# Expert gates and diagonals on ScalarE, routing in three pieces, and a deferred sum, in a product-key expert layer

**Trace summary.** How to read it: one execution, slowest core, us unless ns; L and a number is a source line. 1 busy time by engine, 2 the same in 40 slices (tenths; PEclk the granted TensorE clock), 3 DMA queues, 4 the chain that set the end, 5 groups by cost and what they waited for, 6 DMA issues and landing times.

```text
span 1948.1 us, 18739 instructions
## 1 busy us (share of the span) xinstructions
PE 1573.2 (81%) x4844; PEld 896.2 (46%) x4844; DVE 1389.6 (71%) x3352; ACT 413.4 (21%) x817; POOL 796.5 (41%) x618
## 2 busy tenths in 40 slices
PE   5989999987888895888888887776766777767787
PEld 4867888783444452444445443332222233323332
DVE  4179944347888768777777787776776777777777
ACT  3333333322444211111111111111111111111111
POOL 2432444414333645554444443343433344443342
PEclk9999999988999997999989997888888888888889
DMA  3221322379989886999999999998989899999998
GB/s 116 88 75 65 97 88 96 123 268 375 375 327 355 334 341 248 366 372 372 382 374 385 384 384 403 373 386 340 387 358 380 351 382 383 373 384 386 368 386 344
DMA packets 94141, 602.63 MB, mean 309 GB/s; under 512 B 10352, under 2 KB 12784, under 8 KB 28528
## 3 DMA queue, kind: packets, MB, share of 16 engines
q0 software_dynamic: 73728, 536.90, 68.8%
q1 hardware_dynamic: 20336, 64.88, 9.5%
HBM read 599.65 MB, written 2.10 MB: 309 GB/s over the span
## 4 chain that ended last, share of the span: by engine, by line
PE 31%; DVE 27%; issue 25%; POOL 7%; DMA 6%; ACT 3%; DVEq 1%; POOLq 0%; SPq 0%
PE banks L729 26%; DVE arena L1408 10%; POOL w_lo L1003 5%; DMA arena<-in_uv,eidx 5%; DVE ireg L1417 3%; POOL arena L1060 2%; ACT kiT L972 1%; PE banks L661 1%; DVE tokmaj L1408 1%; DVE maskreg L1408 1%; PE banks L490 1%; PE banks L491 1%; PE banks L492 1%; DVE ireg L1377 1%; DVE kiT L1380 1%
## 5 line engine op out<-in xcount | busy, mean ns | idle before, releaser
L729 PE MATMUL banks<-arena,ireg 128*128 128x512 f32 x2048 | 1017.0, 655 | 312.4 <-DVE ireg L1417 312.3
L1060 POOL DMA_INDIRECT arena<-in_uv,eidx x512 | 562.6, 1099 | 767.7 <-PE banks L729 631.1
L729 PEld LDWEIGHTS banks<-arena,ireg 128*128 128x128 f32 x2048 | 422.1, 211 | 878.9 <-issue 535.4
L1408 DVE CUSTOM_DVE_ANT_0 arena<-arena,tokmaj 128x1024 f32<-128x1024 f32 x288 | 341.1, 1220 | 18.0 <-issue 14.8
L972 ACT ACTIVATE kiT<-kiT 128x2 f32<-128x2 f32 (+1 forms) x258 | 52.5, 203 | 1110.5 <-DVE kiT L1408 1110.5
L1003 POOL TENSOR_TENSOR w_lo<-arena,w_hi 128x1024 fp32r<-128x1024 f32 x61 | 148.3, 2432 | 237.2 <-ACT w_hi L757 237.2
L1417 DVE TENSOR_SCALAR ireg<-cst,kiT 128x128 f32<-128x128 f32 x512 | 177.8, 405 | 93.3 <-ACT kiT L972 87.7
L1435 DVE TENSOR_TENSOR arena<-banks,arena 128x1024 f32<-128x1024 f32 x32 | 39.2, 1225 | 170.7 <-PE banks L729 170.7
L490 PE MATMUL banks<-x_hi,w_hi 128*128 128x512 f32 x328 | 128.8, 393 | 0.0
L492 PE MATMUL banks<-x_hi,w_lo 128*128 128x512 f32 x328 | 127.7, 389 | 0.0
L491 PE MATMUL banks<-xn_lo,w_hi 128*128 128x512 f32 x328 | 127.7, 389 | 0.0
(11 more groups left out here) (194 smaller groups left out, 1757.5 us busy)
## 6 DMA issues: line engine op xcount, KB each, us to landing
arena<-in_w_units SPq DMA_DIRECT2D x105, 512.0 KB, 3.4
arena<-in_uv,eidx POOLq DMA_INDIRECT x512, 9.4
arena<-in_x SPq DMA_DIRECT2D x4, 512.0 KB, 7.6
arena<-in_x SPq DMA_DIRECT2D x1, 2048.0 KB, 12.5
out_h<-arena SPq DMA_DIRECT2D x1, 1536.0 KB, 5.3
vreg<-in_keys_t SPq DMA_DIRECT2D x8, 128.0 KB, 9.2
arena<-in_rows SPq DMA_DIRECT2D x1, 512.0 KB, 13.3
kreg<-in_rows SPq DMA_DIRECT2D x1, 512.0 KB, 11.7
```

The lines of the kernel that those rows point to most:

```text
L729: ins = pe.matmul(banks[:, 4 + 2 * pair + s, :], diag[:, k % DIAGS, :], slots[:, slot(k), D + s * 512:D + (s + 1) * 512], start=(k == 0), ...
L1060: pool.indirect_dma_start(slots[:, slot(k), :], None, uv, bass.IndirectOffsetOnAxis(eidx[:, i % 2, k:k + 1], 0)).then_inc(row_in[slot(k)], 16)
L1408: dve.tensor_tensor_reduce(out=dotjunk(i, k), in0=slots[:, slot(k), 0:D], in1=token, scale=1.0, scalar=0.0, op0=ALU.mult, op1=ALU.add, acc ...
```

**Old kernel.**

| | before |
|---|---|
| median of three runs | 1946.96 us |
| profiled execution | 1949.94 us, span 1948.1 us, granted TensorE clock 0.914 |
| TensorE busy | 1573.2 us (81%) |
| VectorE busy | 1389.6 us (71%) |
| ScalarE busy | 413.4 us (21%) |
| GpSimd busy | 796.5 us (41%) |
| indirect DMA (gather) | 536.90 MB, 68.8% of 16 engines' span |
| chain that ended last | PE 31%, DVE 27%, issue 25%, POOL 7%, DMA 6%, ACT 3% |

**Reference program.**

```python
def peer_layer(xn, peer_wq, peer_k1, peer_k2, peer_u, peer_v):
    ...
    def block(xc):                                   # 128 tokens
        q = (xc @ peer_wq).reshape(TOKEN_BLOCK, PEER_HEADS, 2, PEER_HALF)
        s1 = jnp.einsum('thd,hnd->thn', q[:, :, 0], peer_k1).astype(jnp.float32)
        s2 = jnp.einsum('thd,hnd->thn', q[:, :, 1], peer_k2).astype(jnp.float32)
        v1, i1 = lax.top_k(s1, PEER_TOPK)
        v2, i2 = lax.top_k(s2, PEER_TOPK)
        cand = (v1[..., :, None] + v2[..., None, :]).reshape(TOKEN_BLOCK, PEER_HEADS, PEER_TOPK * PEER_TOPK)
        cidx = (i1[..., :, None] * N_KEYS + i2[..., None, :]).reshape(TOKEN_BLOCK, PEER_HEADS, PEER_TOPK * PEER_TOPK)
        top_s, pos = lax.top_k(cand, PEER_TOPK)
        eidx = jnp.take_along_axis(cidx, pos, axis=-1)
        g = jax.nn.softmax(top_s, axis=-1)
        ue = peer_u[eidx]
        ve = peer_v[eidx]
        act = jax.nn.gelu(jnp.einsum('td,thkd->thk', xc, ue).astype(jnp.float32), approximate=False)
        return jnp.einsum('thk,thkd->td', (g * act).astype(ve.dtype), ve)
```

**Patch.** ScalarE takes over the gate (`wts`, Gelu times probability) and the diagonal, in pairs of steps. The routing of the next head stands behind steps 1, 3 and 5 in three pieces, where before the keys stood behind step 3 and pairs and experts together behind step 7. The dot's elementwise product is written over the u half that it read. From iteration 7 on the sum of an iteration is added behind step 3 of the next one, except the last. The loops start one iteration later in each token block.

```diff
--- before.py
+++ after.py
@@ -246,13 +246,6 @@
         maskreg = sb("maskreg", sum(mask_cols[1:]))[:]
         masks = [maskreg[:, mask_at[b]:mask_at[b] + mask_cols[b]] for b in range(NT)]
 
-        def dotjunk(i, k):
-
-            if i < G_OUT // 4:
-                return junk_early[:, k % 2, :]
-            if i < I_QUERY + PH:
-                return (maskreg[:, 0:D], xn_tok[:, 0, :])[k % 2]
-            return junk_late[:, k % 2, :]
         cst = sb("cst", CONST_COLS)[:]
         ident, tri, iota = cst[:, 0:128], cst[:, 128:256], cst[:, 256:272]
         at = 272
@@ -283,6 +276,7 @@
         gstat = sb("gstat", 3)[:]
         dots = kiT[:, 10 * PTOP:11 * PTOP]
         gel = kiT[:, 11 * PTOP:12 * PTOP]
+        wts = kiT[:, 13 * PTOP:14 * PTOP]
 
 
         const_in = sem("const_in")
@@ -347,6 +341,7 @@
         row_in = [sem(f"row_in{s}") for s in range(RING)]
         dot_done = sem("dot_done")
         gel_done = sem("gel_done")
+        wts_done = sem("wts_done")
         diag_done = sem("diag_done")
         row_free = sem("row_free")
         acc_free = sem("acc_free")
@@ -356,17 +351,18 @@
         ch_dve = sem("ch_dve")
 
         block = ctx.enter_context(nc.Block())
-        def gelu_groups(i, q):
-
-            return [[k] for k in range(4 * q, 4 * q + 4)] if i == ITERS - 1 and q == 3 else [[4 * q, 4 * q + 1], [4 * q + 2, 4 * q + 3]]
+        def gelu_groups(i, j):
+
+            return [[2 * j], [2 * j + 1]] if i == ITERS - 1 and j >= 6 else [[2 * j, 2 * j + 1]]
 
         def for_all_iterations(eng, body, enter=None, leave=None):
 
 
             for i in range(PH):
                 body(0, i)
-            loops = [(PH, I_QUERY)] + [(b * PH, PH) for b in range(2, NT - 1)] + [((NT - 1) * PH, PH - 2)]
+            loops = [(PH + 1, 4)] + [(b * PH + 1, PH - 2) for b in range(2, NT)]
             for first, count in loops:
+                body(0, first - 1)
                 with eng.Fori(0, count // 2) as rr:
                     if enter:
                         enter(rr)
@@ -966,22 +962,32 @@
                 act.activation(sc.rearrange("p a n -> p (a n)"),
                                scores[:, (i + 1) * 2 * NKEY:(i + 2) * 2 * NKEY] if isinstance(r, int) else
                                scores[:, bass.ds((r + (i + 1)) * (2 * NKEY), 2 * NKEY)], ACT.Copy).then_inc(r_in, 1)
-                for q in range(4):
-                    for ks in gelu_groups(i, q):
+                for j in range(PTOP // 2):
+                    q = j // 2
+                    for n_gelu, ks in enumerate(gelu_groups(i, j)):
                         act.wait_ge(dot_done, r * PTOP + (i * PTOP + ks[-1] + 1))
                         act.activation(gel[:, ks[0]:ks[-1] + 1], dots[:, ks[0]:ks[-1] + 1], ACT.Gelu).then_inc(gel_done, 1)
-                    if q == 1:
+                        act.wait_ge(gel_done, r * 8 + (8 * i + j + max(0, j - 6) * (i == ITERS - 1) + n_gelu + 1))
+                        for k in ks:
+                            act.activation(wts[:, k:k + 1], gel[:, k:k + 1], ACT.Copy, scale=gprob[:, i % 2, k:k + 1]).then_inc(wts_done, 1)
+                        for k in ks:
+                            n = i * PTOP + k
+                            act.wait_ge(wts_done, r * PTOP + (n + 1))
+                            act.wait_ge(row_free, r * PTOP + (n + 1 + RING - DIAGS))
+                            act.activation(diag[:, k % DIAGS, :], ident, ACT.Copy, scale=wts[:, k:k + 1]).then_inc(diag_done, 1)
+                    if j == 1:
                         act.wait_ge(r_max, r + (i + 2))
                         act.activation(gprob[:, (i + 1) % 2, :], best, ACT.Exp, bias=gstat[:, 0:1],
                                        accum_out=gstat[:, 1:2]).then_inc(r_exp, 1)
-                    if i < I_QUERY:
-                        side(4 * i + q)
-                    elif i < I_QUERY + PH:
-                        h = i - I_QUERY
-                        if q in (1, 2):
-                            side_query_out(r, h, q - 1)
-                        if q in (0, 1):
-                            split_weights2(r, U_QUERY2 + q, wq2_in[q], h)
+                    if j % 2 == 1:
+                        if i < I_QUERY:
+                            side(4 * i + q)
+                        elif i < I_QUERY + PH:
+                            h = i - I_QUERY
+                            if q in (1, 2):
+                                side_query_out(r, h, q - 1)
+                            if q in (0, 1):
+                                split_weights2(r, U_QUERY2 + q, wq2_in[q], h)
 
             for_all_iterations(act, experts)
 
@@ -1394,45 +1400,47 @@
                 first_scores_out(n)
             ROUTE_LINKS = 11 + 6 + 10
 
-            def experts(r, i):
-                token = xn0 if i < PH else xn_tok[:, i // PH, :]
-                if i in (0, PH):
-                    dve.wait_ge(xn_ready, NT if i else 1)
-                for q in range(4):
-                    for n_gelu, ks in enumerate(gelu_groups(i, q)):
-                        for k in ks:
-                            n = i * PTOP + k
-                            dve.wait_ge(row_in[slot(k)], r * 32 + 16 * (2 * i + k // RING + 1))
-                            if n >= 2 and k % 4 >= 2 or k == 0 and i >= 1:
-                                dve.wait_ge(dot_done, r * PTOP + (n - (1 if k else 0)))
-                            dve.tensor_tensor_reduce(out=dotjunk(i, k), in0=slots[:, slot(k), 0:D], in1=token,
-                                                     scale=1.0, scalar=0.0, op0=ALU.mult, op1=ALU.add,
-                                                     accum_out=dots[:, k:k + 1]).then_inc(dot_done, 1)
-                        dve.wait_ge(gel_done, r * 8 + (8 * i + 2 * q + n_gelu + 1))
-                        if q == 0 and n_gelu == 0:
-                            dve.wait_ge(r_done, r + (i + 1))
-                        for k in ks:
-                            n = i * PTOP + k
-                            dve.wait_ge(row_free, r * PTOP + (n + 1 + RING - DIAGS))
-                            dve.tensor_scalar(diag[:, k % DIAGS, :], ident, gel[:, k:k + 1], gprob[:, i % 2, k:k + 1],
-                                              ALU.mult, ALU.mult).then_inc(diag_done, 1)
-                    if q == 0:
-                        dve.wait_ge(r_in, r + (i + 2))
-                        dve.nop(nofuse=True)
-                        route_keys()
-                    if q == 1:
-                        link.upto(link.count)
-                        route_pairs()
-                        route_experts((i + 1) % 2, r + (i + 2))
-                    if i < I_QUERY:
-                        side(4 * i + q)
-                    elif i < I_QUERY + PH and q >= 2:
-                        side_scores_out(r, i - I_QUERY, q - 2)
+            def add_sum(r, i):
+
                 dve.wait_ge(row_free, r * PTOP + (PTOP * (i + 1) + RING))
                 pair = i % 2 if i >= I_QUERY else 0
                 blk = resid[:, i // PH, :].rearrange("p (h c) -> p h c", h=2)
                 dve.wait_ge(acc_free, r + (i + 2))
                 dve.tensor_tensor(blk, banks[:, 4 + 2 * pair:6 + 2 * pair, :], blk, ALU.add).then_inc(acc_free, 1)
+
+            def experts(r, i):
+                token = xn0 if i < PH else xn_tok[:, i // PH, :]
+                if i in (0, PH):
+                    dve.wait_ge(xn_ready, NT if i else 1)
+                for j in range(PTOP // 2):
+                    q = j // 2
+                    for n_gelu, ks in enumerate(gelu_groups(i, j)):
+                        for k in ks:
+                            n = i * PTOP + k
+                            dve.wait_ge(row_in[slot(k)], r * 32 + 16 * (2 * i + k // RING + 1))
+                            if k % 2 == 0 and i >= 1:
+                                dve.wait_ge(gel_done, r * 8 + (8 * i + j - 7))
+                            dve.tensor_tensor_reduce(out=slots[:, slot(k), 0:D], in0=slots[:, slot(k), 0:D], in1=token,
+                                                     scale=1.0, scalar=0.0, op0=ALU.mult, op1=ALU.add,
+                                                     accum_out=dots[:, k:k + 1]).then_inc(dot_done, 1)
+                    if j == 0:
+                        dve.wait_ge(r_in, r + (i + 2))
+                        dve.nop(nofuse=True)
+                        route_keys()
+                    if j == 1:
+                        link.upto(link.count)
+                        route_pairs()
+                    if j == 1 and i > I_QUERY:
+                        add_sum(r, i - 1)
+                    if j == 2:
+                        route_experts((i + 1) % 2, r + (i + 2))
+                    if j % 2 == 1:
+                        if i < I_QUERY:
+                            side(4 * i + q)
+                        elif i < I_QUERY + PH and q >= 2:
+                            side_scores_out(r, i - I_QUERY, q - 2)
+                if i < I_QUERY or i == ITERS - 1:
```

(1 more changed line is left out.)

**After the run.** The kernel now needs 4.5% less time.

The kernel after takes 1862.17 us (median, 1858.36 to 1864.36) against 1947.51 us before on the same chip: ratio 0.955, interval 0.9518 to 0.9582.

The account below looks back on a forecast made before the run. VectorE's bursts and stops keep the gather short; with them reduced, the DMA becomes the limit. Gains of 72 us late, 12 us middle and 6 us early, 90 us of 1946.96, give 1857 us, between 1825 and 1905.

Parts of the forecast that it names:

- Late iterations: 18 late iterations, the DMA becoming the limit: about 41 us each, against 46 us at 364 GB/s; some 4 us gained each, 72 us.
- Middle iterations: Eight middle iterations, DMA already at 385 GB/s and a share of 0.97, weights travelling too: 1.5 us gained each, 12 us.
- Early iterations: Early iterations, where ScalarE also has attention and weight splits, so gates queue behind them: 6 us gained in all.
- ScalarE's cost: Per pair of rows, two gates at about 0.20 us, two diagonals at most 0.42: under 1.3 us more, 10 us an iteration.
- The other side: ScalarE's longer chain queues in the first 14 iterations, TensorE's clock drops, late iterations lose 2 us each: 1970 us; slower 0.06.
- Load or order: Follow-up theories: load, an iteration takes the longer of VectorE's work and the gather; order, each single VectorE stretch costs gather time.

**Why the prediction was right, and where its terms were off.**

**The time.** Forecast: 1857 us, between 1825 and 1905. Measured: 1862.17 us, against 1947.51. The mechanism held where most of the gain lies, in the late stage: the gather was kept short of work by VectorE's stops, and became the limit. It did not hold in the middle stage.

**Main cause, shown.** Two parts make the gain, and nearly add: the diagonals taken off VectorE (177.8 us of work and 93.3 us of waiting before) and the sum deferred (the wait for TensorE ahead of it fell from 170.7 to 45.4 us). With the three-piece routing in all four kernels: neither part 1968.67 us; the diagonals on ScalarE alone 1904.06 (64.6 us less); the deferred sum alone 1922.92 (45.8 less); both 1862.17 (106.5 less, where the two add to 110.4). The three-piece routing takes back some 18 to 24 us: the same kernel with the routing in two blocks takes 1838.66 us (ratio 0.9458 to the kernel before, against 0.955 with the pieces). In the late stage (iterations 14 to 30) the gather went from 364 to 416 GB/s between 1400 and 1600 us, and its DMA share from 0.90 to 1.01.

**Late iterations: 4 us each, right in size, incomplete in kind.** The forecast was 18 times 4, 72 us; measured are 74.0 us over 17 iterations, 44.5 to 40.2 us each, close to the 41 named and to the 39.4 of the full rate (16.8 MB at 426 GB/s). The 46 us that the forecast took for an iteration before came from 364 GB/s in a window with two of the pauses told next; 46 to 41 would be 5 us, and the sum used 4. Up to 14.0 us of the gain were a pause that the forecast didn't have: VectorE stood still 4.75, 4.61 and 4.68 us before three dots of the kernel before, 92 us apart, at the return of the third token block's loop. The kernel after has none of these. With the diagonals put back on VectorE they are back (15.1 us in two returns), and with the sum back as well (9.62 and 9.44 us before one dot each); with the sum alone put back they aren't. So they come with VectorE's diagonals, in this one loop.

**Middle iterations (6 to 13, cut like all stages here at the issue of an iteration's ninth gather): the step that failed.** Forecast were 1.5 us each, 12 us gained, since the DMA was nearly full there and weights travel too. Measured: 373.9 us before, 375.1 after. The two parts do give time there: 402.1 us with both back, 375.1 with both in. The routing pieces cost 21.7 us of it: in two blocks the stage takes 353.4 us, 20.5 less than before. The forecast counted the pieces only as late blocks of 3 to 4 us and never followed what waits for their result. The Exp of the routing moved ahead of the first weight split on ScalarE (the rounding of a weight tile); the split holds GpSimd's remainder (full minus rounded tile), and that holds the gathers: around 948 us none was issued for 13 us, and the gather fell to 211 GB/s. With that one split put ahead of the Exp, the stage took 366.4 us and the kernel 1845.84, so this order costs time. The path is not settled: the same edit also took away nearly all dots stretched beside GpSimd's remainders (15 dots of over 1.6 us, together 26 us over their 1.22 each, became 4 with 3 us), while GpSimd's waits for the splits stayed at 85.8 and 84.8 us in sum. The other 13 us of the stage aren't settled either. Stretched dots can't be these, as only 3 us of them are left. A candidate that no run tests: the first routing piece (3.3 us) now stands ahead of the dots of steps 2 and 3, and the split behind their diagonals; with the routing in two blocks GpSimd waited only 67.6 us for the splits.

**Early iterations (0 to 5): right in sign, too small.** Forecast: 6 us, since gates would queue behind attention work. Measured: 16.9 us. In the kernel with the change, diagonals on ScalarE give 19.7 us there (330.9 with them back, 311.2 without), though ScalarE carries its side work; the loss by queueing that was feared doesn't show. The pieces cost 11.0 us here; with ScalarE's side work ahead of the Exp the stage still took 309.2 us, so the cause of that is open.

**ScalarE's cost: right.** Forecast was 0.20 us a gate and at most 0.42 us a diagonal, under 1.3 us more a pair and 10 us an iteration. Measured means are 287 ns for a gate, more than forecast, and 390 ns for a diagonal, of overlapping instructions; in the timeline a pair takes 0.48 us for its two gates and 0.69 for its two diagonals, 1.1 us together and 1.3 from the Gelu's start to the last diagonal's end. ScalarE is busy 68 of 200 us late, where it was 21: some 9 us more an iteration. VectorE no longer waits for it.

**The other side (1970 us, by gates and diagonals queued behind ScalarE's side work and a lower TensorE clock in longer pauses): it didn't come.** ScalarE's queue cost no net time in the early stage, and the mean granted clock of the run rose from 0.914 to 0.959, from 0.88 to 0.95 between 1400 and 1600 us.

**Load or order.** That VectorE's chain only has to be shorter than the gather, so that one part would be enough, was wrong: with the sum back at the end of each iteration VectorE waited 105.9 us for rows in a window of 650 us and the kernel still lost 42 us, because it also stood 80.5 us waiting for TensorE. That only stops count was wrong as well: the diagonals back, which bring no long stop but the loop's, cost 61 us, of which 15.1 are those. Reading the ring of 8 slots as the reason (every stay of a row in its slot counts, as the DMA can't start on a slot that isn't free) fits all four numbers, but the number of slots was not varied.

**What to carry to other kernels.**

When a gather through a small ring of slots falls short of its full rate, look at every microsecond between a row's landing and its slot's release; waits and work of the engine in the middle add up there even where that engine has slack on average. When a piece of work is moved earlier, follow its result across all in-order queues: an instruction that waits for it holds all that stands behind it, here a weight split on ScalarE and through it GpSimd, where the remainder and the gathers wait. Take the parts of a bundled change apart: one of the three cost 18 to 24 us and hid under the gain of the others.

**What was not expected of the hardware.**

**A pause at the loop's return.** The chain of waits of the kernel before, at 1410 us, in the third token block's loop, and at 1683 us, in the fourth's (start us, us, what; DVEq is VectorE's sequencer, L370 the loop):

```profile
1410.59 0.06 DVEq L370
1410.65 5.43 issue
1416.08 0.07 DVEq L370
...
1683.59 0.06 DVEq L370
1683.65 0.27 issue
1683.92 0.07 DVEq L370
```

At 1410 us nothing released VectorE for 5.43 us. Such a pause occurs in the kernels with VectorE's diagonals (14.0 us before, 15.1 with the diagonals back, 19.1 with the sum back too) and in none of those without, though they have the same kind of loop. A return alone does not bring it: in the kernel before, the loop of the second token block returned in 0.26 and 0.22 us (959.50 and 1053.87 us) and that of the fourth, with the same operations in its body as the third's, in 0.27 and 0.26 us (1683.65 and 1772.12 us). No run changed the number of VectorE's instructions alone, or where the loop's code lies; the cause is open. The Trainium skill's page "Runtime: NRT & Kernel Launch", section "Instruction fetch mechanics", says that a taken branch whose target isn't in the loaded window makes the engine fetch it first; the trace agrees in the place of the pause; it doesn't show the fetch, or why only one of the loops has it.

**A dot stretched by GpSimd.** VectorE of the kernel after while GpSimd's remainder of 3.29 us ran from 947.67 us:

```profile
947.55 1.22 DVE L1423 CUSTOM_DVE_ANT_0 arena<-arena,tokmaj 128x1024 f32<-128x1024 f32 x1
948.69 0.08 DVE L1423 DVE_READ_ACCUMULATOR2_ANT kiT<- 128x1 f32 x1
948.69 3.35 DVE L1423 CUSTOM_DVE_ANT_0 arena<-arena,tokmaj 128x1024 f32<-128x1024 f32 x1
```

The dot takes 3.35 us instead of 1.22, and the remainder 3.29 instead of 2.36; over the run the remainders' mean rose from 2361 to 2767 ns. In the middle stage of the kernel before, where the remainders fell among routing operations, no dot took over 1.6 us; there a pair of routing operations was stretched, which takes 0.76 us elsewhere and took 2.91 us beside the remainder of 934.79 to 937.15 us:

```profile
934.51 2.91 DVE L1377 TENSOR_TENSOR ireg<-ireg,kiT 128x256 f32<-128x256 f32 x2
```

The Trainium skill's page "SBUF — State Buffer", section "SBUF: two separate sides", says that a VectorE instruction with two SBUF inputs and a GpSimd instruction that reads SBUF exclude each other for a whole instruction; the trace agrees: the first dot ends at about 948.7 us, 2.36 us of remainder behind that end at 951.1 (measured 950.96), and 1.22 us of dot behind the measured end at 952.2 (measured 952.04).
